# Low key parts of the attention scores: 64-row matmuls in pairs on the two halves of the array

**Trace summary.** One profiled execution on the slowest core, in us unless ns is written; L12 is line 12 of the kernel. 1 busy time (PEld: TensorE's weight loads), 2 busy tenths in 40 slices (PEclk: granted clock), 3 DMA queues, 4 the chain that ended last, 5 costly groups with the idle time before them and its releaser, 6 DMA issues. The chain is left out here.

```text
span 2649.0 us, 34467 instructions
## 1 busy us (share of the span) xinstructions
PE 2327.3 (88%) x11464; PEld 1759.8 (66%) x11464; DVE 1896.5 (72%) x2453; ACT 1550.3 (59%) x2036; POOL 331.2 (13%) x268
## 2 busy tenths in 40 slices
PE   7899989459999999929999999998955999999991
PEld 5666658447777776727787777776843777777771
DVE  6775572668988888858566676556266988898885
ACT  5554450437787777725555555555042787778772
POOL 0000020211222111030000000002021222122102
PEclk9999999779999999969999999999976999999996
DMA  3013020649999999852000000002154999999995
GB/s 120 25 52 98 24 72 32 212 151 390 393 404 397 395 392 401 348 172 88 24 24 24 24 24 24 0 24 72 32 197 149 378 403 396 397 396 402 396 369 210
DMA packets 129503, 538.49 MB, mean 203 GB/s; under 512 B 23233, under 2 KB 52033, under 8 KB 80289
## 3 DMA queue, kind: packets, MB, share of 16 engines
q1 hardware_dynamic: 110496, 470.62, 46.7%
q0 software_dynamic: 18944, 67.12, 7.3%
HBM read 487.50 MB, written 50.20 MB: 203 GB/s over the span
## 5 line engine op out<-in xcount | busy, mean ns | idle before, releaser
L1508 DVE TENSOR_TENSOR m_lo_gate<-m_raw_gate,m_hi_gate 128x2048 fp32r<-128x2048 f32 x128 | 289.1, 2289 | 99.6 <-ACT m_hi_gate L1503 99.5
L1503 ACT CAST m_hi_down<-m_raw_down 128x2048 fp32r<-128x2048 f32 x124 | 236.2, 1906 | 106.6 <-PEq L848 67.1
L1508 DVE TENSOR_TENSOR m_lo_down<-m_raw_down,m_hi_down 128x2048 fp32r<-128x2048 f32 x124 | 279.5, 2283 | 10.6 <-ACT m_hi_down L1503 10.2
L1508 DVE TENSOR_TENSOR m_lo_up<-m_raw_up,m_hi_up 128x2048 fp32r<-128x2048 f32 x124 | 283.1, 2283 | 4.8 <-ACT m_hi_up L1503 4.3
L1503 ACT CAST m_hi_gate<-m_raw_gate 128x2048 fp32r<-128x2048 f32 x132 | 246.7, 1906 | 17.9 <-DMA m_raw_gate<-in_moe_w_gate_dram 17.9
L1503 ACT CAST m_hi_up<-m_raw_up 128x2048 fp32r<-128x2048 f32 x128 | 244.5, 1912 | 18.0 <-DMA m_raw_up<-in_moe_w_up_dram 17.1
L1622 PE MATMUL m_G<-m_hi_gate,m_x_hi 128*96 128x512 f32 x512 | 206.2, 403 | 11.4 <-DVE m_x_lo L1732 11.3
L1591 POOL DMA_INDIRECT m_xg<-hn_rows,m_pick x64 | 154.7, 2417 | 417.9 <-PE m_XT L1635 403.0
L1622 PE MATMUL m_U<-m_hi_up,m_x_hi 128*96 128x512 f32 x512 | 205.2, 401 | 0.0
L1623 PE MATMUL m_G<-m_hi_gate,m_x_lo 128*96 128x512 f32 x512 | 204.9, 400 | 0.0
L1624 PE MATMUL m_G<-m_lo_gate,m_x_hi 128*96 128x512 f32 x512 | 202.9, 396 | 0.0
(11 more groups left out here) (382 smaller groups left out, 4989.2 us busy)
## 6 DMA issues: line engine op xcount, KB each, us to landing
m_raw_gate<-in_moe_w_gate_dram SPq DMA_DIRECT2D x128, 1024.0 KB, 10.7
m_raw_up<-in_moe_w_up_dram SPq DMA_DIRECT2D x128, 1024.0 KB, 12.6
m_raw_down<-in_moe_w_down_dram SPq DMA_DIRECT2D x124, 1024.0 KB, 10.5
out_rows<-m_y POOLq DMA_DIRECT2D x64, 384.0 KB, 7.9
a1n_rows<-in_diff_w_qkv_dram SPq DMA_DIRECT2D x21, 512.0 KB, 5.3
out_rows<-a0n_gain SPq DMA_DIRECT2D x1, 8064.0 KB, 37.0
x_res<-in_x_dram SPq DMA_DIRECT2D x4, 1024.0 KB, 9.7
a0n_rows<-in_swa_w_o_dram SPq DMA_DIRECT2D x8, 512.0 KB, 3.3
```

What stands on the lines that cost most here:

```text
L1503: act.copy(self.hi[w][:, cut], self.raw[w][:, cut]).then_inc(self.hi_done[w], 1)
L1508: eng.tensor_tensor(self.lo[w][:, cut], self.raw[w][:, cut], self.hi[w][:, cut].bitcast(F32), ALU.subtract)\
```

**Starting point.**

| what | number |
|---|---|
| median of 3 runs | 2654.62 us (2651.9 to 2655.75) |
| profiled execution, its own time | 2650.67 us |
| span of the profile | 2649.0 us |
| PE busy (share of the span) | 2327.3 us (88%) |
| DVE busy | 1896.5 us (72%) |
| ACT busy | 1550.3 us (59%) |
| score matmuls of the windowed layer (L726) | 61.7 to 362.9 us of the span |
| score matmuls of the differential layer (L1348) | 1227.8 to 1810.4 us of the span |
| PE busy in 1310 to 1390 us | 75.85 of 80 us, granted clock 1.00 |
| DVE busy in the same stretch | 49.41 us |
| ACT busy in the same stretch | 44.70 us |

**Computes.**

```python
# layer 0: 16 query heads in 4 groups, one key head each; 128 queries against 384 keys
logits = jnp.einsum('bqkgd,bskd->bkgqs', qi, kb).astype(jnp.float32)
logits = logits - slopes * dist.astype(jnp.float32)
...
# layer 1: 8 heads with two maps c each; 128 queries against all 1024 keys
logits = jnp.einsum('bqhcd,bshcd->bhcqs', qi, k).astype(jnp.float32) - slopes * dist
a = jax.nn.softmax(logits, axis=-1)
wmap = a[:, :, 0] - lam_full * a[:, :, 1]
return jnp.einsum('bhqs,bshe->bqhe', wmap.astype(v.dtype), v)
```

**Patch.** In both layers the matmuls with the high key part come first, as before over 128 rows. The matmuls with the low key part follow, over the 64 rows that hold the high query part; the product of the two low parts is no longer computed. One such matmul uses rows 0 to 63, the next rows 64 to 127, and they write different PSUM banks. In the differential layer the low key part is therefore written to one half only. The semaphore `scores` is raised by the low matmuls.

```diff
--- before.py
+++ after.py
@@ -722,10 +722,12 @@
                         for h in range(QH):
                             if i >= 1:
                                 pe.wait_ge(biased, 4 * (n - 1) + h + 1)
-                            for k_part in (k_hi, k_lo):
-                                last = pe.matmul(S[:, h, 0:tiles[i] * P], q_parts[:, h, i * P:(i + 1) * P],
-                                                 k_part[:, a * P:(b + 1) * P], start=(k_part is k_hi), stop=(k_part is k_lo))
-                            last.then_inc(scores, 1)
+                            pe.matmul(S[:, h, 0:tiles[i] * P], q_parts[:, h, i * P:(i + 1) * P],
+                                      k_hi[:, a * P:(b + 1) * P], start=True, stop=False)
+                        for h in range(QH):
+                            part = HALVES[h % 2]
+                            pe.matmul(S[:, h, 0:tiles[i] * P], q_parts[part, h, i * P:(i + 1) * P],
+                                      k_lo[part, a * P:(b + 1) * P], start=False, stop=True).then_inc(scores, 1)
 
                     def product(i):
                         n = 8 * g + i
@@ -1272,9 +1274,8 @@
                                                                 scalar=Q_SCALE, in1=q_parts[part, c, cols].bitcast(F32),
                                                                 op0=ALU.mult, op1=ALU.subtract)
                             elif j == 1:
-                                for there in HALVES:
-                                    last = dve.tensor_tensor(k_lo[there, c, cols], out[part],
-                                                             k_hi[part, c, cols].bitcast(F32), ALU.subtract)
+                                last = dve.tensor_tensor(k_lo[part, c, cols], out[part],
+                                                         k_hi[part, c, cols].bitcast(F32), ALU.subtract)
                         if j < 2:
                             last.then_inc(parts_ready, 1)
                         if n == 1 and j < 2 and not last_head:
@@ -1344,11 +1345,15 @@
                             if i >= 1:
                                 pe.wait_ge(biased, 2 * (n - 1) + c + 1)
                             for b in range(2):
-                                for k_part in (k_hi, k_lo):
-                                    last = pe.matmul(S[:, 2 * c + b, :], q_parts[:, c, i * P:(i + 1) * P],
-                                                     k_part[:, c, b * HALF:(b + 1) * HALF],
-                                                     start=(k_part is k_hi), stop=(k_part is k_lo))
-                            last.then_inc(scores, 1)
+                                pe.matmul(S[:, 2 * c + b, :], q_parts[:, c, i * P:(i + 1) * P],
+                                          k_hi[:, c, b * HALF:(b + 1) * HALF], start=True, stop=False)
+
+                        for b in range(2):
+                            for c, part in enumerate(HALVES):
+                                last = pe.matmul(S[:, 2 * c + b, :], q_parts[part, c, i * P:(i + 1) * P],
+                                                 k_lo[part, c, b * HALF:(b + 1) * HALF], start=False, stop=True)
+                                if b == 1:
+                                    last.then_inc(scores, 1)
 
                     def product(i):
                         n = NT * h + i
```

**Estimate beforehand.** The prediction took TensorE to bound both attention loops. Savings of about 14 us in the differential loop and 4 us in the windowed loop sum to 18 us: 2654.6 - 18 = 2636 us, range 2616 to 2656 us.

**Outcome.** Change in run time: +0.43%.

The changed kernel takes 2667.99 us (2664.25 to 2668.83) against 2654.78 us before (four runs of each; the table ahead has three of the kernel before): ratio 1.0043, 95% interval 1.003 to 1.0055, so it is 13 us slower, and the interval reaches from 8 to 14.6 us. The profiled execution took 2668.83 us, its span is 2667.2 us.

What follows compares the result with a forecast made beforehand.

Steps and rivals of the forecast that it cites:

- 0.23 us saved in each of 64 blocks, 14 us: Differential loop: a query block goes from 5.08 us to 4.85 us, saving 0.23 us, 64 times, about 14 us.
- a floor under the steady block (4.7 us): Differential loop: VectorE's own round is near 4.5 us; with the later signal a block can hardly go under 4.7 us.
- a pair costs one slot: Differential loop: two low matmuls side by side take one 0.24 us slot, so 0.48 us leaves each block, 31 us over 64.
- The 0.1 to 0.3 us that the prediction assumed for the two changes of form: Differential loop: the array goes into and out of its split form once a block, assumed 0.1 to 0.3 us for both.
- The windowed layer, 4 us forecast: Windowed loop: 32 blocks with shorter rows and other waits save 0.12 us each, 4 us.
- the dropped low-key copies lie off the path: VectorE's dropped low-key copies lie beside the next projection and give nothing.
- The strongest way to the other side: Both loops: serial halves, 0.2 us form switching in each of 96 blocks, added signal wait; about 2674 us; slower by over 0.2%: 0.11.

**Why the prediction was wrong.**

- **Main cause.** The change signals the scores of the first map of a block after seven matmuls and not after four, so VectorE starts 2.03 us after TensorE began the block's scores and not 1.37 us. In the differential layer this costs at both ends of a head: 0.66 us between the scores of blocks 1 and 2 (2.57 to 3.23 us) and 0.88 us between the last scores and the last products (10.77 to 11.65 us). With the order changed alone and every matmul over the full 128 rows, the kernel took 2668.68 us against 2656.69 us, a loss of 12 us; the change itself loses 13 us (2667.99 against 2654.78 us).
- **The step that failed: 0.23 us saved in each of 64 blocks, 14 us.** The prediction took the saving of a middle block and multiplied it by all blocks, with TensorE as the limit of the whole loop. A middle block saved 0.12 us (5.08 to 4.96 us), and the first and last blocks of a head have no such steady state: with one set of score banks, block 2 waits for VectorE to read block 1, and from block 5 on VectorE, which has an extra 1.22 us of weight splitting there, no longer waits for scores, so its later start is passed on whole. From its first pass over block 5 to the last products it takes 19.56 us before and 19.55 us after. The prediction counted the later signal only as a floor under the steady block (4.7 us), which was not reached; at the ends it is latency on the path.
- **That a pair costs one slot** was right in kind and mis-sized. Two halves do overlap (four 64-row matmuls take 0.73 us, four full ones 1.08 us). But 0.1 us is lost at the change into the split form, about 0.1 us between two pairs and about 0.1 us at the change back, so the scores of a block went from 1.94 to 1.76 us, 0.18 us in place of 0.48 us; and the products then start 1.43 us after the transposes in place of 1.36 us, which leaves the 0.12 us. The 0.1 to 0.3 us that the prediction assumed for the two changes of form was right, with 0.2 us measured; the loss between two pairs was not in its sum. The Trainium skill, in TensorEngine Tiling (Array Packing), section Tiling Modes, says that changing the tiling mode drains the TensorE. The trace fits that, with starts 0.33 us apart at the change and 0.23 us among full matmuls, but doesn't show it: the starts of two pairs, with no change of mode between them, lie 0.34 us apart.
- **What the pairs give back.** About 0.45 us between blocks 2 and 7 and 0.11 us ahead of block 1, together 0.56 us in each of the first seven heads. With a pair finished after each map, so that the signal was early again, the ends were 2.54 and 10.48 us, both a little under those of before, but a lone pair costs 0.43 us until the next full matmul, the scores of a block took 2.17 us, and the kernel took 2671.96 us. Of the two orders tried, neither has both the early signal and cheap pairs.
- **The windowed layer, 4 us forecast.** Its block stayed at 5.87 to 5.89 us, and with the change there alone the kernel took 2657.26 us against 2656.69 us, ratio 1.0002 (0.9993 to 1.0012). With 384 columns a slot is only 0.17 us, so the changes of form eat nearly the whole saving: the scores of a block, from their first matmul to the transposes, took 167.70 - 165.90 = 1.80 us before and 169.79 - 168.03 = 1.76 us after, and the products then start 1.33 us after the transposes in place of 1.27 us.
- **That the dropped low-key copies lie off the path** was right: the first scores of a head start 28.07 us after its first projection in both traces.
- **The strongest way to the other side**, about 2674 us, was named as the halves running one after the other, 0.2 us for the change of form in each of 96 blocks, and a wait from the later signal, which had no price. The halves overlap; the wait was the part that mattered. That its time lies near the measured one is luck.
- **The sum.** In each of the first seven heads 1.54 us are lost at the ends and 0.56 us come back, about 1 us net, so 7 us. The last head, from its first projection to its last product, took 84.16 us after the change and 81.97 us with the windowed layer alone changed, in traces whose clock didn't fall there: another 2.2 us, because the stretch between blocks 2 and 7 gains nothing (28.66 to 30.27 us). That is 9 us of the 13 us, and the interval of the measured loss reaches from 8 to 14.6 us. In the profiled execution of the change the clock fell in two further heads (80.0 and 79.1 us in place of 78.4 us, together 2.4 us), in that of before in the last one (1.6 us). The few us left may lie in such falls, in the windowed layer, or between the last output projection of that layer and the first projection of the differential one. That stretch, with the same code, took 726.8 and 726.9 us in the two profiles whose differential layer is as before and 728.6 to 731.2 us in the four with it altered. Which of them the timed runs carry stays open.

**What to carry to other kernels.**

When work on the busiest engine is regrouped, look at when the consumer's signal now comes, and price that at the start and end of every loop, where here nothing hid the later start, before multiplying the saving of a middle iteration by the count. Pairing small matmuls on halves of the array may pay only if several pairs stand in one visit to the split form: here two pairs in one visit saved 0.18 us of a block's scores (1.94 to 1.76 us), and two visits of one pair each cost 0.23 us (1.94 to 2.17 us).

**What the runs showed of the hardware.**

A lone pair of 64-row matmuls holds up the next full matmul for 0.43 us, a second pair in the same visit starts after 0.34 us, and full matmuls follow each other after 0.23 us. A weight load of 64 rows takes as long as one of 128 (184 and 188 ns, medians).

TensorE's granted clock fell to its lower level (1.2 in place of 2.4 GHz) for longer, or more often, in the altered kernels. Busy time of each engine in a stretch of the windowed layer (PE, PEld, DVE, ACT, POOL, then the granted clock, the DMA engines' share and their GB/s), before:

```profile
155.00:175.00 20.00, 15.58 (x70) 10.90 (x70) 17.55 (x66) 13.40 (x40) 0.00 (x0) 0.91 0.00 1
```

With the windowed layer alone changed:

```profile
155.00:175.00 20.00, 16.33 (x71) 9.85 (x70) 16.69 (x62) 13.02 (x40) 0.00 (x0) 0.83 0.01 1
```

In the three kernels with 64-row matmuls in that layer the stretch has 0.83, in the three without them 0.91; before the clock fell TensorE had stood idle twice there in both, for 1.74 and 1.35 us before the change and for 1.81 and 1.35 us after it. In the differential layer TensorE was busy for 12.21 of the last 14 us of a head before the change and 11.29 us after it. Before, the clock stayed up through the first seven heads; in the three kernels whose heads end later (the change, its order alone, pairs in four blocks of a head) it fell once to three times in them, most often at the end of a head; with a pair after each map and an early signal it stayed up there. Why it strikes some heads and not others was not tried.
